# Roots of the key norm on ScalarE, the second gate half behind the first scores, and gated query weights multiplied in fp32

**Profile.** One profiled execution on the slowest core, in us unless ns is written; L12 is line 12 of the kernel. 1 busy time (PEld: TensorE's weight loads), 2 busy tenths in 40 slices (PEclk: granted clock), 3 DMA queues, 4 the chain that ended last, 5 costly groups with the idle time before them and its releaser, 6 DMA issues.

```text
span 277.7 us, 3688 instructions; the slowest of 8 cores (272.9 to 277.7 us)
## 1 busy us (share of the span) xinstructions
PE 254.5 (92%) x1404; PEld 217.0 (78%) x1404; DVE 217.6 (78%) x294; ACT 179.9 (65%) x237; POOL 95.8 (34%) x75
## 2 busy tenths in 40 slices
PE   0599999999999899999999999999999999999981
PEld 0599999979889888764677878888888888888760
DVE  1379968787999999999767579899998779687643
ACT  3699607875664552048777777959888777876711
POOL 0000033885648798989642990000000000000000
PEclk9999999999999999999999999999999999999998
DMA  7999974004044334999810397779999999999102
GB/s 119 353 322 320 334 235 156 1 1 153 0 135 179 143 153 163 309 304 294 309 59 13 151 345 250 221 263 358 302 340 338 352 336 345 349 347 347 41 0 78
DMA packets 10015, 61.21 MB, mean 220 GB/s; under 512 B 1114, under 2 KB 1548, under 8 KB 3468
## 3 DMA queue, kind: packets, MB, share of 16 engines
q1 hardware_dynamic: 9996, 60.97, 65.6%
HBM read 60.44 MB, written 0.52 MB: 220 GB/s over the span
## 4 chain that ended last, share of the span: by engine, by line
PE 49%; DMA 22%; ACT 10%; DVE 8%; POOL 7%; issue 2%; DVEq 0%; SPq 0%; ACTq 0%
DMA raw<-in_F_5a 10%; PE ps L396 9%; PE ps L398 9%; PE ps L397 9%; DMA raw<-in_F_7a 6%; POOL ring_lo L1148 5%; DMA w_gv<-in_GV 4%; PE ps L441 4%; PE ps L443 4%; PE ps L450 4%; DVE more_lo L1283 3%; DMA raw<-in_XT 3%; ACT more_hi L821 3%; PE ps L418 3%; PE ps L545 2%
## 5 line engine op out<-in xcount | busy, mean ns | idle before, releaser
L821 ACT CAST ring_hi<-raw 128x2048 fp32r<-128x2048 f32 x30 | 56.7, 1909 | 10.9 <-DMA raw<-in_F_6b 2.6
L1283 DVE TENSOR_TENSOR ring_lo<-raw,ring_hi 128x2048 fp32r<-128x2048 f32 x21 | 47.7, 2289 | 8.0 <-ACT ring_hi L821 8.0
L1148 POOL TENSOR_TENSOR ring_lo<-raw,ring_hi 128x2048 fp32r<-128x2048 f32 x9 | 41.7, 4637 | 7.4 <-ACT ring_hi L821 6.2
L1413 DVE TENSOR_SCALAR_CACHE_REDUCE junk<-scores,key 128x1024 bf16<-128x1024 f32 x32 | 40.9, 1279 | 1.1
L1283 DVE TENSOR_TENSOR more_lo<-raw,more_hi 128x2048 fp32r<-128x2048 f32 x12 | 27.2, 2289 | 5.3 <-ACT more_hi L821 5.2
L441 PE MATMUL ps<-ring_hi,xt_hi 128*128 128x340 f32 x64 | 21.8, 345 | 10.4 <-ACT xt_hi L829 10.4
L396 PE MATMUL ps<-ring_hi,xt_hi 128*128 128x256 f32 (+1 forms) x88 | 26.5, 301 | 1.0 <-ACT ak L829 1.0
L821 ACT CAST more_hi<-raw 128x2048 fp32r<-128x2048 f32 x12 | 22.7, 1910 | 5.0 <-DMA raw<-in_F_7a 2.3
L398 PE MATMUL ps<-ring_hi,xt_lo 128*128 128x256 f32 (+1 forms) x88 | 25.7, 293 | 0.0
L397 PE MATMUL ps<-ring_lo,xt_hi 128*128 128x256 f32 (+1 forms) x88 | 25.7, 292 | 0.0
L443 PE MATMUL ps<-ring_lo,xt_hi 128*128 128x340 f32 x64 | 21.6, 341 | 0.0
(11 more groups left out here) (281 smaller groups left out, 664.4 us busy)
## 6 DMA issues: line engine op xcount, KB each, us to landing
raw<-in_XN SPq DMA_DIRECT2D x3, 1024.0 KB, 6.2
raw<-in_WO SPq DMA_DIRECT2D x3, 1024.0 KB, 6.1
raw<-in_XT SPq DMA_DIRECT2D x2, 1024.0 KB, 14.3
raw<-in_DQ SPq DMA_DIRECT2D x2, 1024.0 KB, 6.2
w_gr<-in_GR SPq DMA_DIRECT2D x2, 1024.0 KB, 8.6
w_gv<-in_GV SPq DMA_DIRECT2D x2, 1024.0 KB, 13.2
raw<-in_F_0a SPq DMA_DIRECT2D x2, 1024.0 KB, 12.8
raw<-in_F_0b SPq DMA_DIRECT2D x2, 1024.0 KB, 6.2
```

Source lines behind the costliest of these rows:

```text
L821: act.copy(split_of(n)[0], raw_of(n)).then_inc(q["w_hi"], 1)
L1148: pool.tensor_tensor(lo, raw_of(n), hi.bitcast(F32), ALU.subtract).then_inc(q["low_g"], 1)
L1283: dve.tensor_tensor(lo, raw_of(n), hi.bitcast(F32), ALU.subtract).then_inc(q["low_v"], 1)
L1413: link(dve.tensor_scalar(junk[:], scores[:], thr, None, ALU.is_ge, ALU.add, accum_out=count[:]))
```

**Timings so far.**

| what | before |
|---|---|
| time, median of 3 | 277.51 us |
| profiled execution: time, span of its slowest core | 279.43 us, 277.7 us |
| spans of the 8 cores | 272.9 to 277.7 us |
| PE busy | 254.5 us (92%) |
| DVE busy | 217.6 us (78%) |
| ACT busy | 179.9 us (65%) |
| POOL busy | 95.8 us (34%) |
| chain that ended last | PE 49%, DMA 22%, ACT 10%, DVE 8%, POOL 7% |
| moved by DMA | 61.21 MB, mean 220 GB/s |

**Computes.**

```python
h = rmsnorm(x, norm_mix_pre)                      # x: 1024 x 1024, fp32
g_q, g_k, g_v, g_lr, g_r, d_q, d_k, d_v, i_q, i_k, i_w = split(h @ w_in)
#    256  256  512   16   512  512  128  128  256   64    4  columns
g_log = log_sigmoid(g_lr @ gla_gate_w2 + gla_gate_b) / 16
gla_out = gla_mixer(g_q, g_k, g_v, g_log, g_r)    # chunks of 64, state carried on
i_q, d_q, d_k = rope(i_q), rope(d_q), rope(d_k)
i_k = rope(layernorm(i_k, idx_k_norm_w, idx_k_norm_b))
score = sum_h(i_w[h] * relu(i_q[h] @ i_k.T))      # 4 indexer heads of 64
sel = top_k(score, 256)                           # allowed keys only
dsa_out = softmax(d_q @ d_k[sel].T / sqrt(128)) @ d_v[sel]
x = x + rmsnorm(concat(gla_out, dsa_out) @ w_out)
x = x + rmsnorm(relu(rmsnorm(x) @ w_ff1) ** 2 @ w_ff2)
```

**Patch.**

- The roots of the token norm and of the indexer key norm go from GpSimd (`pow`) to ScalarE (`Ln`, then `Exp` with -0.5).
- The last low products of `KU` go block by block, the first half of the key norm starts after four blocks, and the split of `KG` stands between the halves.
- The second half of the gate (absolute value, exponential, logarithm, subtraction) and the sums `later` go behind the first four scores, the sums from GpSimd to VectorE; the indexer logits use banks 2 to 5, and GLA keys 5 move behind the first four logits.
- The GLA query weights `GQ` are not split: eight fp32 matmuls on `own_t`. The loads `GR0` and `GR1` wait for `dq_half` and not for `gq_ready`, and `WO1` goes behind them.
- GpSimd's split of `XN1` goes ahead of the first two weightings.

```diff
 # SyncE
+                if n == "GQ":
+                    sp.wait_ge(q["gq_ready"], 1)
...
             load("WO0")
-            load("WO1")
...
-            sp.wait_ge(q["gq_ready"], 1)
+            sp.wait_ge(q["dq_half"], 1)
             load_whole("GR0")
             load_whole("GR1")
+            load("WO1")
             load("WO2")
 # TensorE
-                ku_low(2 * j, TOKEN_BLOCKS)
-                ku_low(2 * j + 1, TOKEN_BLOCKS)
+                if j < 3:
+                    ku_low(2 * j, TOKEN_BLOCKS)
+                    ku_low(2 * j + 1, TOKEN_BLOCKS)
+            for p in TOKEN_BLOCKS:
+                ku_low(6, (p,))
+                ku_low(7, (p,))
...
             gla_keys(7, 4, KT)
-            gla_keys(6)
+            gla_keys(6, 0, 4)
...
-            gla_keys(5, 0, 4)
...
-            gla_keys(5, 4, KT)
+            gla_keys(6, 4, KT)
...
+            pe.wait_ge(q["g_ready"], 1)
             pe.wait_ge(q["ik_t_lo"], 2)
             indexer_logits(0)
+            gla_keys(5)
+            indexer_logits(1)
             gla_keys(4)
-            indexer_logits(1)
             gla_keys(3)
...
-            full_projection("GQ", 3, q["gq_ready"])
+            w_gq = raw_of("GQ").rearrange("p (k n) -> p k n", k=KT)
+            for k in range(KT):
+                m = pe.matmul(ps[:, 3, 0:256], own_t[:, k, :], w_gq[:, k, :], start=(k == 0), stop=(k == KT - 1))
 # ScalarE
+            act.wait_ge(q["mean_ready"], 1)
+            link(act.activation(rstd[:], mean_sq[:], ACT.Ln))
+            act.activation(rstd[:], rstd[:], ACT.Exp, scale=-0.5).then_inc(q["rstd_ready"], 1)
...
-            high("XN0")
             act.wait_ge(q["iq_ready"], 1)
             scaled(iq_n[:], ps[:, 7, 0:256], own_rstd).then_inc(q["iq_nat"], 1)
+            act.wait_ge(q["ik_var"], 1)
+            link(act.activation(ik_stat[:, 2, :], ik_stat[:, 1, :], ACT.Ln))
+            act.activation(ik_stat[:, 2, :], ik_stat[:, 2, :], ACT.Exp, scale=-0.5).then_inc(q["ik_rstd"], 1)
...
+            high("XN0")
...
-            link(gate_abs(1))
...
-            link(gate_exp(1))
...
-            gate_ln(1)
+            link(gate_abs(1))
             for j in range(2 * IDX_HEADS):
...
                 if j == 1:
                     gla_keys(7)
+                    link(gate_exp(1))
+                if j == 2:
+                    gate_ln(1)
...
-            high("GQ")
 # GpSimd
-            pool.tensor_tensor(rstd[:], mean_sq[:], half_neg[:], ALU.pow).then_inc(q["rstd_ready"], 1)
...
-            pool.tensor_tensor(ik_stat[:, 2, :], ik_stat[:, 1, :], half_neg[:], ALU.pow).then_inc(q["ik_rstd"], 1)
...
             low("DQ0")
+            low("XN1")
             weigh(6)
             weigh(5)
-            low("XN1")
             weigh(4)
             low("DQ1")
             weigh(3)
-            low("GQ")
 # VectorE
-            low("KG")
...
             for i, half in enumerate((slice(4, 8), slice(0, 4))):
-                dve.wait_ge(q["ku_ready"], NB - 1 + i)
                 if i:
-                    dve.wait_ge(q["kd_evac"], 3)
+                    low("KG")
+                dve.wait_ge(q["ku_ready"], NB if i else NB // 2)
+                if i:
+                    dve.wait_ge(q["kd_evac"], OWN)
...
-            log_gates(1)
+
+            def sums_of_later():
...
+                link(dve.tensor_tensor(later[:, 4, :], gate[:, 6, :], gate[:, 5, :], ALU.add))
+                dve.tensor_tensor(later[:, 3, :], later[:, 4, :], gate[:, 4, :], ALU.add).then_inc(q["later_ready"], 1)
...
+                link(dve.tensor_tensor(later[:, 2, :], later[:, 3, :], gate[:, 3, :], ALU.add))
+                link(dve.tensor_tensor(later[:, 1, :], later[:, 2, :], gate[:, 2, :], ALU.add))
+                dve.tensor_tensor(later[:, 0, :], later[:, 1, :], gate[:, 1, :], ALU.add).then_inc(q["later_ready"], 1)
...
+                if j == IDX_HEADS - 1:
+                    log_gates(1)
+                    sums_of_later()
```

More of the change, by code:

```diff
@@ L78 @@
 INDEX = {n: i for i, n in enumerate(CHUNKS)}
-SLOT = {"IQ": 2, "KG": 3, "XN0": 0, "DQ0": 1, "XN1": 2, "DQ1": 0, "GQ": 1, "XN2": 0,
+SLOT = {"IQ": 2, "KG": 3, "XN0": 0, "DQ0": 1, "XN1": 2, "DQ1": 0, "XN2": 0,
         "XN3": 2, "WO0": 3, "WO1": 2, "WO2": 1, "WO3": 0}
@@ L110 @@
     _last[RAW_SLOT[_n]] = _n
-SPLIT = [n for n in CHUNKS if n[:2] != "XT"]
+SPLIT = [n for n in CHUNKS if n in SLOT]
 HIGH_COUNT = {n: i + 1 for i, n in enumerate(SPLIT)}
@@ L225, in block_program @@
                         for a in (ring_hi, ring_lo))
-        half_neg = sb("half_neg", [P, NB])
         eps_col = sb("eps_col", [P, 1])
@@ L300, in used @@
             name, value = {"IQ": ("iq_ready", 1), "DQ0": ("dq_half", 1), "DQ1": ("dq_ready", 1),
-                           "GQ": ("gq_ready", 1), "KG": ("kg_ready", NB), "WO0": ("wo_used", 1),
+                           "KG": ("kg_ready", NB), "WO0": ("wo_used", 1),
                            "WO1": ("wo_used", 2), "WO2": ("wo_used", 3), "WO3": ("out_ready", 1)}[n]
@@ L307, in block_program @@
         GLA_T_BANKS, LOGIT_BANKS = (2, 1), (6, 4)
-        Z_BANKS, IDX_BANKS, X1_BANKS, PROB_BANKS = (2, 6), (4, 5, 6, 7), (0, 1, 6, 7), (2, 0, 7)
+        Z_BANKS, IDX_BANKS, X1_BANKS, PROB_BANKS = (2, 6), (2, 3, 4, 5), (0, 1, 6, 7), (2, 0, 7)
         block = base.enter_context(nc.Block())
@@ L314, in free @@
             def free(n):
-                if n.startswith("XT"):
+                if n == "GQ":
+                    sp.wait_ge(q["gq_ready"], 1)
+                elif n.startswith("XT"):
                     sp.wait_ge(q["xt_lo_done"], 2 * int(n[2]) + 2)
@@ L485, in gla_keys @@
                     m.then_inc(q["kg_ready"], 1)
-            pe.wait_ge(q["kd_evac"], 4)
+            pe.wait_ge(q["kd_evac"], 1)
             full_projection("IQ", 7, q["iq_ready"])
@@ L527, in indexer_logits @@
                         pe.wait_ge(q["idx_relu"], h + 1)
-                    elif h == 2:
-                        pe.wait_ge(q["g_ready"], 2)
                     cols = slice(hh * HALF, (hh + 1) * HALF)
@@ L594, in _ @@
             gla_keys(0)
-            full_projection("GQ", 3, q["gq_ready"])
+            pe.wait_ge(*raw_landed("GQ"))
+            pe.wait_ge(q["own_t_done"], 1)
+            w_gq = raw_of("GQ").rearrange("p (k n) -> p k n", k=KT)
+            for k in range(KT):
+                m = pe.matmul(ps[:, 3, 0:256], own_t[:, k, :], w_gq[:, k, :], start=(k == 0), stop=(k == KT - 1))
+            m.then_inc(q["gq_ready"], 1)
             token_sums(2)
@@ L864, in dsa_keys @@
                 scaled(kv_n[:, p, :], ps[:, p, 0:256], rstd[:, p:p + 1]).then_inc(q["kd_evac"], 1)
+            act.wait_ge(q["u_nat"], 1)
+            for p in (7, 6, 5, 4):
+                dsa_keys(p)
             act.wait_ge(q["ku_ready"], NB - 1)
             for p in (3, 2, 1):
-                dsa_keys(p)
-            act.wait_ge(q["u_nat"], 1)
-            for p in (7, 6, 5, 4):
                 dsa_keys(p)
@@ L874, in _ @@
                      g_nat[:].rearrange("p b (o n) -> p b o n", o=1).to_broadcast([P, NB, 2, GATE_RANK])).then_inc(q["g_hi"], 1)
+            act.wait_ge(q["ku_ready"], NB)
             dsa_keys(0)
-            act.wait_ge(q["ku_ready"], NB)
-            high("XN0")
             act.wait_ge(q["iq_ready"], 1)
             scaled(iq_n[:], ps[:, 7, 0:256], own_rstd).then_inc(q["iq_nat"], 1)
+            act.wait_ge(q["ik_var"], 1)
+            link(act.activation(ik_stat[:, 2, :], ik_stat[:, 1, :], ACT.Ln))
+            act.activation(ik_stat[:, 2, :], ik_stat[:, 2, :], ACT.Exp, scale=-0.5).then_inc(q["ik_rstd"], 1)
             for i, bank in ((1, 6), (0, 5)):
@@ L919, in _ @@
             link(gate_abs(0))
+            act.wait_ge(q["iq_roped"], 1)
+            act.copy(iq_h[:], iq_d[:, :, 0:IDX_DIM]).then_inc(q["iq_high"], 1)
             link(gate_exp(0))
             gate_ln(0)
-            act.wait_ge(q["iq_roped"], 1)
-            act.copy(iq_h[:], iq_d[:, :, 0:IDX_DIM]).then_inc(q["iq_high"], 1)
-            link(gate_abs(1))
             act.wait_ge(q["iq_t_ready"], 1)
             act.copy(iq_s[:], ps[:, 5, :]).then_inc(q["iq_t_hi"], 1)
-            link(gate_exp(1))
             for hh in range(2):
@@ L1161, in _ @@
             pool.memset(eps_col[:], EPS).then_inc(q["eps_set"], 1)
-            link(pool.memset(half_neg[:], -0.5))
             pool.wait_ge(q["squared"], 1)
             pool.memset(g_parts[:, :, 3 * GATE_RANK:GATE_ROWS].bitcast(F32), 1.0)
-            pool.wait_ge(q["mean_ready"], 1)
-            pool.tensor_tensor(rstd[:], mean_sq[:], half_neg[:], ALU.pow).then_inc(q["rstd_ready"], 1)
             pool.wait_ge(q["rstd_ready"], 1)
@@ L1174, in _ @@
                                ALU.subtract).then_inc(q["g_lo"], 1)
-            pool.wait_ge(q["ik_var"], 1)
-            pool.tensor_tensor(ik_stat[:, 2, :], ik_stat[:, 1, :], half_neg[:], ALU.pow).then_inc(q["ik_rstd"], 1)
             pool.wait_ge(q["rope_in"], 16)
@@ L1188, in _ @@
             low("XN0")
```

(17 more changed lines are left out.)

**Estimate beforehand.** TensorE's logits chain ended last ahead of the softmax; after the change VectorE's mask would bound it, a gain of 2.8 us. Less a little for stream slots not freed earlier: 277.5 - 2.5 = 275.0 us, range 273.0 to 277.0.

**After the run.** Slower: a run takes 1.2% more time than it did.

The changed kernel takes 281.6 us (281.57 and 281.69) where the kernel before takes 277.89 (median of 6): a ratio of 1.0124, 95% interval 1.007 to 1.0177. It is 1.2% slower. The forecast was 275.0 us.

A forecast was written before the change was run, and what follows sets the result against it.

The forecast's parts named there:

- by about as much; I count that as zero: GpSimd: dropping the query split saves work, a split moved ahead of the first weighting delays token sums; net zero.
- 11.70 us wait for the value weights: TensorE's chain to the first logits: this wait should halve to about 6 us, with gate weights out of the queue.
- logits come about 5 us earlier: Ahead of the softmax: first logits come about 5 us earlier and stop being last, leaving the mask.
- the mask, ready near 137.9 us: VectorE's chain: masked logits start at the mask, near 137.9 and not at 140.74, a gain of 2.8 us.
- The score path: Indexer scores before the search: first scores some 2.4 us earlier, second ones some 0.6 us later.
- The root on ScalarE: Key norm: its root costs 2.04 us on GpSimd and some 0.6 us on ScalarE, an estimate.
- The strongest way to a slower kernel: Gate steps on ScalarE and VectorE between scores hold the search back over 4 us, beyond 3.49 us slack: 278.3 us.

**Why the prediction was wrong.**

The main cause of the 1.2% is one moved instruction on GpSimd, the low part of the token chunk `XN1`, from behind the first two weightings of the GLA keys to ahead of them. With the whole change the kernel took 283.54 us and with that one split put back 280.19, where the kernel before took 280.27 on the same chip.

1. **The forecast set two things off against each other: GpSimd no longer splits the query weights, and the split moved ahead delays the token sums (the products of tokens and weighted keys) "by about as much; I count that as zero".** This step failed, and it decided the side. The relief and the delay lie in different places. The split takes 4.6 us; with it in its old place GpSimd has only 2.57 us of idle time ahead of the first weighting. So with it moved ahead that is through 43.2 us after the mean squares instead of 41.2, and TensorE, which had nothing else to do, idled 2.33 us, not 0.41. The relief comes 20 us later, where the split of the query weights had stood, and there it is worth little: with the query and load part alone, GpSimd idled 4.10 us for ScalarE, which itself had waited for TensorE's second half of the DSA queries, and its next weighting started 0.5 us sooner.

2. **The delay was not only carried, it grew.** With the split put back, the first masked logits start 101.2 us after the mean squares. With the whole change they start at 103.8 in the cores whose clock stayed and at 106.3 in the others. Of these 5.1 us, 1.9 are the late weighting; 1.5 are the clock, which was 0.57 to 0.64 from 80 to 84 us right behind TensorE's idle stretch (block 1 is weighted at 75.9 and not 74.4); 1.7 come behind that. In these cores the late GpSimd chain overlaps more of VectorE's mask. Under VectorE's scan one step of 0.73 us took 2.72 before the change too, and takes 2.61 now; what is added are two sums of the own block's products that take 1.7 us each, where one does in the cores whose clock stayed and none did before. TensorE idles 1.0 us for the rotated keys and 0.2 us for these products. How much of the 1.7 us each of these makes was not measured by itself. The slowest core sets the time, and on both chips at full clock three or four cores of eight had the low clock. The kernel before with nothing changed but the order of this split showed the same two groups of cores.

3. **The forecast read an 11.70 us wait for the value weights in the logits' chain, and had the logits come about 5 us earlier by halving it.** This step failed too; it is why nothing stood against the loss. 11.70 us was the time from the load's issue to its landing, along which the chain was followed back. It was not idle time. TensorE's waits in the kernel before, core 0, from 110 to 145 us (total, times, longest) have:

```profile
PE ps L418 <- DMA w_gv<-in_GV: 0.5, 1, 0.5
```

While the weights travelled, TensorE made token sums and the gate projection. The most to be had was 0.5 us here and 0.7 in core 4, and in most cores none: core 5 has no such wait in its list, and five of eight cores reached the first masked logits at 101.2 to 101.3 us, against 102.0 in core 0. The load itself got shorter, 8.7 us from issue to landing instead of 13.2 in the median. But it was also issued later, in core 7 at 79.1 us after the mean squares and not at 76.3, and its two parts landed there at 86.4 and 89.6 us, where they had landed at 84.6 and 88.4. With the query and load part alone the ratio was 0.998, interval 0.9959 to 1.0.

4. **By the forecast the masked logits would then wait for the mask, ready near 137.9 us.** This failed with the step before. In the changed kernel the mask is ready at 136.5 in the slowest core and the logits come at 143.27. The mask never was the last; with the split put back it is ready 2.6 us ahead of the logits.

5. **The score path was read rightly up to the search, but its worth was nothing.** The forecast said that an earlier key norm would be given back by VectorE's gate step and five sums ahead of the fifth score. So it is: the first score starts 2.5 us sooner (2.4 were forecast), the fifth 0.1 us later (0.6 were forecast), and the search starts 31.05 us after the mean squares, 30.96 before. The root on ScalarE took 0.45 us, not 0.6, and the five sums 0.41 to 0.43 us each. The mask itself came 1.1 us later (99.5 and not 98.4), of which about 1 us arose in steps of its own (in core 0 the one that marks the ties took 1.70 us and not 0.75); that was not forecast. The mask is not last, so none of this counts.

6. **The strongest way to a slower kernel** was put on the gate steps between the scores, at over 4 us of delay and 278.3 us. The time did come out slower, at 281.6 us, but by another way. The range of 273 to 277 had no room for a cost that had been set to zero without a row.

At a lower clock the loss was gone. On a chip that granted the slowest cores 0.81 throughout this stage, TensorE found the first weighted block ready with the split in either place (0.02 to 0.03 us of idle time), and the two orders took the same time, 307.11 us with the split ahead and 307.67 with it put back.

What stays open:

- The norm and score part was not timed by itself at full clock; all of the change but the order of that split together gave 0.9991.
- On a chip that granted 0.92 to 0.95 over the span, the change with the split put back took 291.52 us where the kernel before took 289.07 and the query and load part alone 288.61. So 2.9 us go there with the norm and score part, or with the granted clock: 0.81 between 68 and 80 us in two cores with that part, and in none with the query and load part alone. Which it is was not found.
- How much a faster GpSimd alone would give is not settled. TensorE comes close behind it, with 0.2 to 0.4 us of idle time for the own block's products in the changed kernel. With three key blocks left without their rotation GpSimd was done 3.3 us sooner and the logits came no sooner, on a chip with a lower clock in that stage.

**What to carry to other kernels.**

A long piece of a load in the chain that ended last is the time from issue to landing; before it is priced, look in the list of waits for how long an engine stood idle for it, core by core. When an instruction is moved ahead of another on an in-order engine, compare its length with the idle time there (4.6 against 2.57 us here, and the difference is the 2.0 us by which the first weighting came late) and ask which engine starves while it runs; the gain elsewhere on that engine did not pay for it here. Count steps from a common event in each core, here the mean squares: the spread of the start (36.3 to 38.8 us) hides shifts of 2 us otherwise.

**What the runs showed of the hardware.**

- **An idle stretch of TensorE cost more than itself, in part of the cores.** Behind 2.33 us of idle time, the clock in four of eight cores was 0.57 to 0.64 from 80 to 84 us, and products of 256 columns started every 0.21 us and not every 0.12. With the split alone moved in the kernel before, 2.06 us of idle time were followed by such a clock in four of eight cores again. At 0.41 us of idle time no core fell. Which cores fall changes from run to run: 2, 3, 4 and 7 in one, 1, 4 and 7 in another. The Trainium skill, "TensorE: Matmul & The Clock Gate", section "What's actually happening", says that the clock is halved, to 1.2 GHz, by how busy the array has lately been; the trace agrees as to the level, 0.21 us being close to 256 columns at 1.2 GHz (0.213 us, an estimate from that page).
- **A GpSimd step stood still under VectorE's scan of two inputs.** In the changed kernel's core 7, and then in core 0 of the kernel before:

```profile
128.91 2.28 DVE L1442 TENSOR_TENSOR_SCAN run<-ties 128x1024 f32<-128x1024 f32 x1
...
129.09 2.61 POOL L1173 TENSOR_TENSOR kv_n<-kv_n,key_rot 128x256 f32<-128x256 f32 x1
131.67 0.72 POOL L1174 TENSOR_TENSOR kv_n<-kv_n,key_rot 128x256 f32<-128x256 f32 x1
```

```profile
128.93 1.43 POOL L1243 TENSOR_TENSOR own_gla<-own_gla,q_n 128x256 f32<-128x256 f32 x2
130.22 2.28 DVE L1430 TENSOR_TENSOR_SCAN run<-ties 128x1024 f32<-128x1024 f32 x1
130.30 3.41 POOL L1243 TENSOR_TENSOR own_gla<-own_gla,k_n 128x256 f32<-128x256 f32 x2
```

  The scan reads `ties` twice. The same sum takes 0.72 us right behind it. In the kernel before, two products take 1.43 us ahead of the scan and 3.41 under it. The Trainium skill, "SBUF — State Buffer", section "Who interferes with whom", says that a VectorE instruction with two SBUF inputs contends with a GpSimd instruction that reads SBUF; the trace agrees, with 2.61 against 0.72 us. So a delay of GpSimd can grow when it slides under more such operations: in the changed kernel's core 7 two further sums took 1.7 us each, beside the two-input steps behind the scan.
- **Eight matmuls of an fp32 weight, 256 columns each, took 3.62 us** (16 records, 106.34 to 109.96 us), where 24 of split parts took about 2.9 (both with the key block ahead of them 5.98 us in the kernel before, and such a block 3.1): dropping a split does not relieve TensorE.
- **The key norm's root cost little on ScalarE.** GpSimd's `pow` on a tile of 128x8 took 3.63 us for the tokens and 2.04 us for the keys in the kernel before. `Ln` and `Exp` on the same tiles took 0.21 us each on ScalarE, 0.45 us from the start of the first to the end of the second.
